# Moving a depthwise width-3 convolution from TensorE to ScalarE and VectorE in a two-layer hybrid decoder trunk

**Profile.** One profiled execution on the slowest core, in us unless ns is written; L12 is line 12 of the kernel. 1 busy time (PEld: TensorE's weight loads), 2 busy tenths in 40 slices (PEclk: granted clock), 3 DMA queues, 4 the chain that ended last, 5 costly groups with the idle time before them and its releaser, 6 DMA issues.

```text
span 2489.6 us, 43351 instructions; the slowest of 8 cores (2479.2 to 2489.6 us)
## 1 busy us (share of the span) xinstructions
PE 2379.4 (96%) x15888; PEld 1411.6 (57%) x15888; DVE 903.0 (36%) x1729; ACT 1043.5 (42%) x1986; POOL 247.8 (10%) x471
## 2 busy tenths in 40 slices
PE   3999999999999899999999999999999999999997
PEld 1555555565667555556565555655455666555564
DVE  1155520226531215451033543031656205365412
ACT  3543541354262454253264444245526316443521
POOL 1111011011111010011010011001000101101000
PEclk9999999999999999999999999999999999999999
DMA  9888565879777895357465355577545745745642
GB/s 167 155 138 136 87 111 86 143 114 166 122 116 116 197 186 93 52 99 123 77 104 101 69 101 96 84 178 151 104 71 85 130 74 97 121 80 90 106 77 76
DMA packets 79755, 278.59 MB, mean 112 GB/s; under 512 B 9600, under 2 KB 11904, under 8 KB 79360
## 3 DMA queue, kind: packets, MB, share of 16 engines
q0 software_dynamic: 67248, 244.38, 58.8%
q1 hardware_dynamic: 12304, 31.43, 4.5%
HBM read 510.42 MB, written 13.65 MB: 211 GB/s over the span
## 4 chain that ended last, share of the span: by engine, by line
PE 84%; DMA 5%; DVE 4%; issue 3%; ACT 3%; SPq 0%; POOL 0%; DVEq 0%; ACTq 0%; POOLq 0%
PE pall L546 84%; DMA wslot<-w_ada 2%; DMA bigB<-xin 1%; DVE bigB L986 1%; DVE bigA L986 1%; ACT regB L928 1%; DMA xB<-xin 1%; DMA wslot<-w_ff 1%; DVE tmp L986 1%; DVE xB L986 0%; ACT regA L928 0%; DVE xA L986 0%; ACT pall L902 0%; DMA xA<-xin 0%; DVE regB L986 0%
## 5 line engine op out<-in xcount | busy, mean ns | idle before, releaser
L546 PE MATMUL pall<-regB,wslot 128*128 128x384 bf16 x3888 | 669.5, 326 | 8.8 <-ACT regB L928 7.1
L546 PE MATMUL pall<-regA,wslot 128*128 128x384 bf16 (+4 forms) x3888 | 646.2, 320 | 6.8 <-DMA wslot<-w_in 2.7
L546 PEld LDWEIGHTS pall<-regB,wslot 128*128 128x128 bf16 x3888 | 375.0, 98 | 265.8 <-issue 26.9
L546 PEld LDWEIGHTS pall<-regA,wslot 128*128 128x128 bf16 x3888 | 374.1, 98 | 238.4 <-issue 32.8
L546 PE MATMUL pall<-bigB,wslot 128*128 128x384 bf16 (+1 forms) x2752 | 464.1, 323 | 3.0 <-DVE bigB L986 3.0
L546 PE MATMUL pall<-bigA,wslot 128*128 128x384 bf16 (+1 forms) x2688 | 439.5, 319 | 9.7 <-DMA wslot<-w_ff 6.6
L546 PEld LDWEIGHTS pall<-bigB,wslot 128*128 128x128 bf16 (+1 forms) x2752 | 262.6, 98 | 175.9 <-issue 6.4
L546 PEld LDWEIGHTS pall<-bigA,wslot 128*128 128x128 bf16 x2688 | 262.6, 98 | 164.1 <-issue 17.2
L869 ACT ACTIVATE sqA<-pall 128x384 bf16<-128x384 f32 (+1 forms) x96 | 45.4, 473 | 394.7 <-PE pall L546 394.5
L1285 POOL DMA_DIRECT2D wslot<-w_ff x192 | 101.8, 531 | 898.8 <-PE pall L546 898.8
L856 ACT ACTIVATE bigB<-pall 128x384 bf16<-128x384 f32 x192 | 94.3, 491 | 153.9 <-PE pall L546 153.9
(11 more groups left out here) (119 smaller groups left out, 1743.0 us busy)
## 6 DMA issues: line engine op xcount, KB each, us to landing
wslot<-w_ff POOLq DMA_DIRECT2D x192, 512.0 KB, 7.2
wslot<-w_in POOLq DMA_DIRECT2D x150, 512.0 KB, 10.3
wslot<-w_ada POOLq DMA_DIRECT2D x48, 512.0 KB, 10.0
wslot<-w_brc POOLq DMA_DIRECT2D x24, 512.0 KB, 6.0
wslot<-w_bra POOLq DMA_DIRECT2D x24, 512.0 KB, 5.8
wslot<-w_o POOLq DMA_DIRECT2D x24, 512.0 KB, 6.2
xA<-xin SPq DMA_DIRECT2D x12, 384.0 KB, 12.2
xB<-xin SPq DMA_DIRECT2D x12, 384.0 KB, 15.4
```

The source lines that it names most:

```text
L546: return e.matmul(out, lhsT=lhsT, rhs=rhs, start=start, stop=stop, **kw)
```

**Starting point.**

| | before |
|---|---|
| time, median of 3 (us) | 2489.21 (2489.21 to 2489.71) |
| the profiled execution's own time / span of its slowest core (us) | 2491.24 / 2489.6 |
| PE busy | 2379.4 us, 96% |
| DVE busy | 903.0 us, 36% |
| ACT busy | 1043.5 us, 42% |
| granted clock, by core | 0.992 to 0.995 of full speed |
| share of PE matmuls in the chain that ended last | 84% |
| matmuls with a diagonal matrix | 288 of the prompt layout, 48 of the sample layout |
| building of the diagonals on DVE | 144 instructions, mean 249 ns |

**Computes.**

```python
def short_conv(u, prefix, conv_w):
    # depthwise causal width-3 conv: out[t] = sum_j w[j] * u[t - (CONV_WIDTH-1) + j]
    ext = jnp.concatenate([prefix.astype(u.dtype), u], axis=1)
    L = u.shape[1]
    y = conv_w[0] * ext[:, 0:L]
    for j in range(1, CONV_WIDTH):
        y = y + conv_w[j] * ext[:, j:j + L]
    return y, ext[:, -(CONV_WIDTH - 1):]
...
    b_g, c_g, xc, q, k, v, gates = jnp.split(proj, SPLITS, axis=-1)
    conv_out, conv_tail = short_conv(c_g * xc, conv_prefix, conv_w)
    y_conv = jnp.einsum('blc,cd->bld', b_g * conv_out, w_br_conv)
    attn_out, k_tail, v_tail = attn_fn(...)
    y_attn = jnp.einsum('bla,ad->bld', attn_out, w_br_attn)
    g_conv, g_attn = jnp.split(jax.nn.sigmoid(gates), N_BRANCH, axis=-1)
    mixed = jnp.einsum('bld,de->ble', g_conv * y_conv + g_attn * y_attn, w_o)
```

**Change tried.** The three diagonal matmuls are gone, with the 24 diagonal matrices, the identity, and the PSUM bank of each convolution step. At the same place in the list ScalarE writes w[0]*u into one of three float32 buffers in SBUF; VectorE adds w[1]*u and w[2]*u with two scalar_tensor_tensor operations in place, each waiting for the one before it, and then multiplies by b_g, now with float32 SBUF data instead of PSUM. The last tile has a second, strided set of taps for its 128 sample tokens.

```diff
-            S += weave(kvq(B) + gates(B, 0), [[("diag", g, l, i)] for i in range(4)], [3, 6, 9, 12])
+            S += kvq(B) + gates(B, 0)
...
-            elif (s[0] in DENSE and s[0] != "ff2") or s[0] in ("ada", "conv") or (s[0] == "ff2" and s[4] == 0):
+            elif (s[0] in DENSE and s[0] != "ff2") or s[0] == "ada" or (s[0] == "ff2" and s[4] == 0):
...
-    diag = sb("diag", [128, 24, 128], BF16)
-    identb = sb("identb", [128, 128], BF16)
+    ysum = sb("ysum", [128, 3, TW], F32)
...
-        def conv(s):
...
-            for j in range(3):
-                ins = mm(bank(b)[:, g.off + g.lo:g.off + g.P], diag[:, j * 8 + m, :], u_p[g.S][:, m, g.lo + j:g.P + j], j == 0, j == 2)
-            if g.last:
-                for j in range(3):
-                    ins = mm(bank(b)[:, g.P:TW].rearrange("p (s i) -> p s i", i=8), diag[:, j * 8 + m, :], u_s[:, m, :, j:j + 8], j == 0, j == 2)
-            ps_full.done(ins, s)
-            emptied[b] = (v_evac, (s,))
...
+        def first_tap(s):
+            _, t, l, m = s
+            g = Geo(t, l)
+            n = conv_no[s[1:]]
+            y = ysum[:, n % 3, :]
+            if n >= 3:
+                act.wait_ge(v_evac, ("conv",) + conv_seq[n - 3])
+            act.wait_ge(v_u, "u", t, l, m)
+            if g.S == 0 and g.g > 0:
+                act.wait_ge(v_u, "head", t, l)
+            act.wait_ge(c_here, "all")
+            w = vecsT[:, row(32, l) + m:row(32, l) + m + 1]
+            if g.last:
+                a_conv.done(copy(y[:, g.P:TW].rearrange("p (s i) -> p s i", i=8), u_s[:, m, :, 0:8], scale=w))
+            a_conv.done(copy(y[:, g.lo:g.P], u_p[g.S][:, m, g.lo:g.P], scale=w), s[1:])
...
         def conv(s):
             _, t, l, m = s
             g = Geo(t, l)
-            dve.wait_ge(ps_full, s)
+            y = ysum[:, conv_no[s[1:]] % 3, :]
+            dve.wait_ge(a_conv, *s[1:])
+            for j in (1, 2):
+                w = vecsT[:, row(32, l) + 8 * j + m:row(32, l) + 8 * j + m + 1]
+                ins = e.scalar_tensor_tensor(out=y[:, g.lo:g.P], in0=u_p[g.S][:, m, g.lo + j:g.P + j], scalar=w, in1=y[:, g.lo:g.P], op0=ALU.mult, op1=ALU.add)
+                v_conv.done(ins, ("p", j) + s[1:])
+                if g.last:
+                    ins = e.scalar_tensor_tensor(out=wide(y[:, g.P:TW]), in0=u_s[:, m, :, j:j + 8], scalar=w, in1=wide(y[:, g.P:TW]), op0=ALU.mult, op1=ALU.add)
+                    v_conv.done(ins, ("s", j) + s[1:])
+                dve.wait_ge(v_conv, "s" if g.last else "p", j, *s[1:])
             dve.wait_ge(a_evac, ("bg", t, l, m))
             bv = big[g.S][:, 16 + m, g.lo:TW]
-            v_evac.done(tt(bv, bank(plan.bank[s])[:, g.off + g.lo:g.W], bv, ALU.mult), (s,))
+            v_evac.done(tt(bv, y[:, g.lo:TW], bv, ALU.mult), (s,))
...
-        def diagonals(s):
...
-            for k in range(6 * i, 6 * i + 6):
-                v_set.done(ts(diag[:, k, :], identb[:], vecsT[:, row(32, l) + k:row(33, l) + k], ALU.mult), *([("diag", gg, l)] if k == 23 else []))
```

More of the change, by code:

```diff
@@ L498, in emit @@
     v_evac, v_u, v_norm, v_hb, v_prob, v_rd, v_mlp, v_set, v_kv = (signal(n) for n in ("v_evac", "v_u", "v_norm", "v_hb", "v_prob", "v_rd", "v_mlp", "v_set", "v_kv"))
+    a_conv, v_conv = signal("a_conv"), signal("v_conv")
     w_here = [signal("w_here%d" % i, 16) for i in range(NW)]
@@ L779, in tensor_program @@
                 values(s)
-            elif kind == "conv":
-                conv(s)
             elif kind == "sc":
@@ L969, in scalar_program @@
                 inverse(s)
+            elif kind == "conv":
+                first_tap(s)
     tmp_of = {}
@@ L978, in emit @@
     xr_no = {k_: i_ for i_, k_ in enumerate(xr_seq)}
+    conv_seq = [s_[1:] for s_ in steps if s_[0] == "conv"]
+    conv_no = {k_: i_ for i_, k_ in enumerate(conv_seq)}
     cg_seq = [s_[1:] for s_ in steps if s_[0] == "cg"]
@@ L1269, in vector_program @@
                 mlp(s)
-            elif kind == "diag":
-                diagonals(s)
             elif kind == "save":
@@ L1278, in gpsimd_program @@
         e = pool.e
-        id_here.done(e.dma_start(out=identb[:], in_=ident_d), ("id",))
         for i in range(4):
```

**Forecast.** TensorE bounds the 32.1 us stretch before, VectorE after at 40 us: 7.9 us more a pass, 47 in six, other effects nothing or about cancelling; forecast 2537 us, between 2506 and 2572.

**After the run.** Run time went up by 4.1%.

| | before | after |
|---|---|---|
| time (us) | 2489.5 | 2593.6 and 2594.2 |
| ratio | 1 | 1.0413, 95% interval 1.0378 to 1.0448 |
| span of the profiled execution (us) | 2489.6 | 2592.0 |
| PE busy | 2379.4 us | 2369.8 us |
| DVE busy | 903.0 us | 989.4 us |

The kernel became 4.1% slower, 103 us; 1.9% was forecast, and the time lies above the range. (The two times are those of executions in which both halves of the chip ran at the same clock.) VectorE's busy time rose by 86 us, TensorE's fell by only 10 although 336 matmuls are gone: some of those that are left last longer at a lower clock.

What follows compares the result with a forecast made beforehand.

Steps and rivals of the forecast that it cites:

- The credit for the removed matmuls: TensorE's path between tile A's first convolution and tile B's w_br_conv: three matmuls a convolution cost 0.48 us, 46 us in six passes.
- The change of the limiting engine: Same stretch: VectorE's 40.0 us exceed TensorE's 24.4 and the former 32.1, so 7.9 us more a pass, 47 in six.
- the 36 us in which VectorE had built the diagonals: Building the diagonals lies where VectorE has slack, so removing its 36 us gains nothing.
- the narrow tile and the sample tokens: Second layer's narrower first tile, about 3 us less, and last tile's extra sample operations, 3 to 5 more, about cancel.
- the size of the stretch: VectorE per pass: sixteen convolutions 28.2 us, eight gated products 3.7, seven attention operations 8.1, 40.0 us in all.
- The price of a step: Each convolution on VectorE: scalar_tensor_tensor assumed to cost 0.55 us like other elementwise operations, so 0.65 + 0.65 + 0.46 = 1.76 us.
- The hand-over from ScalarE: ScalarE gains a copy of half a microsecond a step and stays below VectorE; no wait was added.
- The other side: scalar_tensor_tensor on bf16 u near 0.3 us, VectorE catches up in idle time: about 2458 us; chance of faster 0.06.

**Why the forecast had the direction right and the size wrong.**

**The main cause.** VectorE executes in order, and the convolution, one operation a step before (the product with b_g), is now three dependent ones: two adds and the product, 1.98 us a step, 16 steps a pass, packed behind 16 projections that also carry eight gated products and seven attention operations of VectorE. In pass 3, a full one of the six, it is 45.9 us from the first add to the last product, all but 2.3 of them operations and the short steps between dependent ones, in a stretch for which TensorE needed 32 us with the matmuls and needs 24 without them. So TensorE waits for VectorE ahead of each tile's w_br_conv output (98 us of its waits end with a convolution product; before the change none did). That VectorE's work sets the time is shown both ways: with one of the two adds left out the kernel was 57 us faster than the changed one, and with three unread matmuls a step put back beside the new work (PE busy 42 us longer) only 5 us slower.

**The credit for the removed matmuls: right.** The forecast took 0.48 us off TensorE's path for the three matmuls of a step, 46 us in all. With the convolution left out on every engine the kernel was 43 us faster than before the change (ratio 0.9826, 0.9802 to 0.9849).

**The change of the limiting engine: right.** The forecast had VectorE at 40.0 us a pass against 32.1 of the whole stretch before, hence slower by 7.9 us a pass, 47 in all; the full passes in fact became 16 to 20 us longer, 103 us in all with the narrow one. That the 36 us in which VectorE had built the diagonals would give nothing back (outside the stretch the passes changed by 1 us in sum), and that the narrow tile and the sample tokens would about cancel, also held: the narrow pass lost 13.8 us, the two with sample tokens 19.1 and 19.7, the other three 16.3 to 17.6.

**The step that failed: the size of the stretch.** The forecast summed VectorE's operations, priced like others in the trace, to 40.0 us a pass, and closed the sum with them. In pass 3 it was 48.0 us from the place of the first convolution to the end of TensorE's last wait: 3.5 of the missing 8 by the price of the steps, 2.3 in waits for ScalarE (1.85 and 0.46), 1.8 in waits for TensorE and 0.2 from the last product to the matmul behind it. Slower matmuls behind the waits come on top. So four terms were too small or absent.

- The price of a step. It assumed that an add (a scalar_tensor_tensor) costs what a two-operand operation of the same width costs, 0.55 us, with 0.10 us to a dependent one: 1.76 us a step. It takes 0.615 us, and the product starts 0.17 us behind the second add: 1.98 us a step. That is 3.5 us a full pass, about 20 in all. The Trainium skill, "VectorE: DVE Perf Modes", section "The TRN2 errata — SBUF-src ops pay a fixed extra latency per instruction", gives (N+151)/0.96 ns for a float32 tensor_tensor, an estimate of 557 ns at 384 columns; the trace agrees for that operation (554 to 559 ns), and the scalar_tensor_tensor rows lie 60 ns above it.
- The clock. TensorE's waits brought its granted clock from 0.994 to 0.969 of full speed on average, 0.67 in the w_br_conv projections of tile B in pass 3. With unread matmuls put into the waits the clock stood at 0.992 again and the kernel was 13 us faster. The forecast had no term for it. The mean clock alone would have suggested 65 us: wrong, since for much of the time at the lower level TensorE had nothing to do (in pass 3, waits of 16.6 us against matmuls that lost 1.5 us behind the last of them).
- The hand-over from ScalarE. ScalarE does its tap in order too, behind the evacuation of b_g and a 1.02 us exponential, so in pass 3 VectorE began 1.85 us after the place where the first convolution had stood; its product had begun 0.84 after it. With ScalarE's tap left out, so that VectorE could begin as soon as u was there, the kernel was 11 us faster. The forecast compared ScalarE's load with VectorE's and took the hand-over as free.
- VectorE's own waits for TensorE. When tile A's last convolution chunk is done, the next thing in VectorE's order is the first gated product, which TensorE has yet to compute: 0.73 and then 1.09 us idle in each of the five full passes, 0.62 in the narrow one, 9.7 us in all. The forecast let VectorE run through without a wait. No run took this away by itself.

20 + 13 + 11 + 10 makes 54 of the 56 us by which the loss exceeded the forecast, but the terms are not quite apart. With the clock restored VectorE's waits for TensorE shrank from 1.82 us to 1.0 or 1.1 in passes 3 to 6, so some 3 us are counted twice. The first term is worked out from one pass's timeline, and the clock's and the hand-over's shares come from two runs that were not combined. The hand-over's 11 us are 0.4% of the time, where the times of the kernel before the change themselves spread by 0.3% (2488.8 to 2495.6 us).

**The other side.** The stated way to a faster kernel was an add near 0.3 us on bf16 data. It takes 0.615, so that was far off. Even with one add a step in place of two the kernel was 1.8% slower than before.

On the clock, the Trainium skill, "TensorE: Matmul & The Clock Gate", section "HAM oscillation — how this bites in real kernels", tells of a kernel in which each wait sends TensorE to half rate and the next burst starts there; the trace agrees (0.79 and 0.67 in the two stretches of pass 3 with its waits, 1.00 on either side, and 25 matmuls behind the last wait in 5.72 us, in place of 4.22 with the clock restored). The same page, section "Terms", prices the time at the lower level at half of itself. As an estimate by that rule, raising the mean from 0.969 to 0.992 over 2592 us takes away 119 us at the lower level and is worth 60 us; the run with the clock restored measured 13, and the measurement decides.

**What to carry to other kernels.**

Taking work off the busiest engine pays only if the stretch where the work lands has room on the engine that receives it, in program order: sum that stretch, and do not go by the profile's shares of the span (VectorE was 36% busy over the span before the change and 38% after it, but 85% in these 46 us, the rest being mostly the steps between dependent operations). Such a sum is a lower bound once the receiver becomes the limit; add the hand-overs at its start and at each turn where it waits for the engine that it has held up, and what TensorE loses in clock right behind its waits. Read a drop of the mean granted clock as a symptom until a run with the clock restored prices it.

**What the runs showed of the hardware.**

- A scalar_tensor_tensor with bf16 data and a float32 accumulator takes 0.615 us at 384 columns, 0.48 at 256 and 0.345 at 128, some 0.06 us above a tensor_tensor of the same width (0.554, 0.424, 0.28 to 0.29); bf16 for both tensor inputs, with a float32 output, hardly shortened it (0.612 and 0.609 at 384).
- The three dependent VectorE operations of a step follow each other 0.10 and 0.17 us after the end of the one before, while an independent one starts 0.08 us before that end (0.48 us after the start of a product of 0.56).
- TensorE was brought to the lower of its two levels in stretches where it had waited 1.5 to 2.8 us, four times, with one matmul in between: behind the last wait for tile B neighbouring matmuls started 0.32 us apart, then 0.16 again. Unread matmuls in those waits, which left 0.3 to 0.5 us idle in each of them, kept it at the upper one in the same stretches.
